# Query and key weights in another layout, eight modulation tiles in the dense layer, and plain loads of the rotary keys in a hybrid decoder step

## The diff under test

Four things are done. (1) The query weights come from memory with 128 columns for each head: 64 plain ones, the 32 rotary ones and the same 32 with their halves exchanged; odd heads have the rotary columns first, and VectorE rotates straight from PSUM, without a rotation product on TensorE. The key weights for the latent queries come already turned, 1 MB, two heads on the 128 rows, without turning on TensorE and copying by ScalarE. (2) The last eight of the 24 late modulation tiles go from the attention stage to the dense layer, one behind each of its pairs 1 to 8, and the dense loop is written out on three engines. (3) The token pages of sequences 2 and 3 are loaded by SP instead of GpSimd. (4) The rotary keys of the cache come by 64 plain loads, 32 on each of GpSimd and SP, instead of 16 gathers on GpSimd, and two pages that lie side by side take one product. Besides, the score parts of a sample group come in the order 1, 2, 0 instead of 2, 0, 1, with two waits placed between them.

The diff, cut to its core:

```diff
-ADA0, IN0, ADAR, ADA1, LAT, WO = 0, 8, 11, 27, 51, 55
-GU, DOWN = 59, 81
+ADA0, IN0, ADAR, ADA1, LAT, WO = 0, 8, 11, 27, 43, 47
+GU, DOWN = 51, 81
...
+    order = []
+    for j in range(FC // 2):
+        order += [("gate_up", 2 * j), ("gate_up", 2 * j + 1)]
+        if 1 <= j <= DC:
+            order.append(("ada", j - 1))
+    return order
...
-    wqb = latcache[:, 0:2, :, :].rearrange("p a b c -> p (a b c)")[:, 0:QC * H * QK].rearrange(
+    wqb = latcache[:, 0:3, :, :].rearrange("p a b c -> p (a b c)")[:, 0:QC * H * P].rearrange(
         "p (k n) -> p k n", k=QC)
...
-    wkT = sb("wkT", [64, 2, KVR], c=c1)
...
-    pages_all = sb("pages_all", [P, 2, NPG], I32, c=c1)
-    rope_rows = sb("rope_rows", [P, 2, NPG], I32, c=c1)
...
+    wkT = late[:, 0:H // 2 * KVR].rearrange("p (h r) -> p h r", h=H // 2)
...
+    def load_rope(eng, ids_, b, n):
+        rows = slice(32 * (b % 4), 32 * (b % 4) + 32)
+        return eng.dma_start(rope_page(b // 4, n)[rows, :], a["cache_k_rope"][ds(ids_[b][n], 1), :, :].rearrange("a r t -> (a r) t"))
...
+            sp.wait_ge(s["q_ready"], H)
+            for n in range(NPG):
+                load_rope(sp, sample_pages, b, n).then_inc(ring_ready[(LAT + b - 4) % NS], 16)
+        sp.wait_ge(s["s_done"], H)
+        sample_pages = page_ids(sp, range(2, NB - 1))
+        for n in range(NPG):
+            load_tokens(sp, sample_pages, 2, n).then_inc(lat_ready[2], 16)
+        sp.wait_ge(s["o_done"], H)
+        for n in range(NPG):
+            load_tokens(sp, sample_pages, 3, n).then_inc(lat_ready[3], 16)
...
-        with sp.Fori(0, 2) as i:
-            for j in range(4):
-                for w, src in enumerate((wg0, wu0)):
-                    fill8(GU + 2 * j + w, 256, one(src, i * 4 + j), i * NS)
-        for j in range(8, 11):
-            for w, src in enumerate((wg0, wu0)):
-                fill8(GU + 2 * j + w, 256, src[:, j, :])
+        for kind, i in ffn_order():
+            n = FFN_AT[kind, i]
+            if kind == "gate_up":
+                fill8(n, 256, (wg0, wu0)[i % 2][:, i // 2, :])
+            else:
+                sp.wait_ge(s["units"], unit(n - NS))
+                fill(n % NS, ring[:, n % NS, :], wada[1, :, i, 4096:6144])
         with sp.Fori(0, 2) as i:
...
-        g.dma_start(wqb, a["mla_w_qb"][0].rearrange("(c p) n -> p c n", p=P)).then_inc(s["pool_in"], 16)
-        for j in range(4):
-            g.dma_start(pages_all[32 * j:32 * j + 32, :, :], a["page_table"].rearrange("(u j) n -> j u n", j=4)[j].unsqueeze(0).to_broadcast(
-                [32, 2, NPG])).then_inc(s["rope_in"], 16)
+        g.dma_start(wqb, a["mla_w_qb"].rearrange("p (c n) -> p c n", c=QC)).then_inc(s["pool_in"], 16)
+        g.dma_start(wkT, a["mla_wk_turned"].rearrange("p (h r) -> p h r", h=H // 2)).then_inc(s["wkt_in"], 16)
...
-        def rope_keys(g_):
-            for n in range(NPG):
-                g.indirect_dma_start(out=rope_page(g_, n), out_offset=None, in_=a["cache_k_rope"].rearrange("a r t -> (a r) t"),
-                                     in_offset=bass.IndirectOffsetOnAxis(ap=rope_rows[:, g_, n:n + 1], axis=0)).then_inc(s["rope_in"], 16)
-        turned(2)
-        g.wait_ge(s["wk_turned"], H)
+        g.wait_ge(s["k_done"], H // 2)
+        turned(3)
         g.wait_ge(s["q_done"], H)
         turned(0)
         turned(1)
-        turned(3)
+        turned(2)
         g.wait_ge(s["q_ready"], H)
-        rope_keys(0)
-        g.wait_ge(s["rope_in"], 64 + 16 * NPG)
-        rope_keys(1)
+        for b in range(4):
+            sample_pages = page_ids(g, (b,))
+            for n in range(NPG):
+                load_rope(g, sample_pages, b, n).then_inc(s["rope_in"], 16)
         g.wait_ge(s["s_done"], DC)
         tokens(0)
         g.wait_ge(s["s_done"], H)
         tokens(1)
...
-        def head_back(h):
-            pe.wait_ge(s["q_copied"], h + 1)
-            if h:
-                pe.wait_ge(s["q_ready"], h)
-            else:
-                pe.wait_ge(s["ltok_copied"], 3)
-            mm(bank[4][64:96, 0:T], cst[64:96, C_ROT:C_ROT + ROPE], qT[64:96, h, :], start=True, stop=True).then_inc(s["q_rotated"], 1)
-            pe.wait_ge(s["wk_copied"], h + 1)
+        def sample_query(pair):
+            pe.wait_ge(s["q_copied"], 2 * pair + 2)
+            if pair == 0:
+                pe.wait_ge(s["wkt_in"], 16)
             for c in range(KC):
-                q0 = (c * H + h) * NB
-                m = mm(bank[7][:, q0:q0 + NB], wkT[:, h % 2, c * P:(c + 1) * P], qT[0:NOPE, h, TP:T], start=True, stop=True)
+                for u in range(2):
+                    rows, q0 = slice(64 * u, 64 * u + 64), (c * (H // 2) + pair) * NB
+                    m = mm(bank[(7, 6)[u]][:, q0:q0 + NB], wkT[rows, pair, c * P:(c + 1) * P], qT[rows, 2 * pair + u, TP:T], start=True, stop=True)
             m.then_inc(s["qlat_done"], 1)
...
+            if h >= 3:
+                pe.wait_ge(s["q_copied"], h - 2)
+                pe.wait_ge(s["q_ready"], h - 2)
             for k in range(QC):
-                m = mm(bank[h % 2][0:QK, 0:T], wqb[:, k, h * QK:(h + 1) * QK], projT[:, k, :], start=k == 0, stop=k == QC - 1)
+                m = mm(bank[QBANK[h % 3]][:, 0:T], wqb[:, k, h * P:(h + 1) * P], projT[:, k, :], start=k == 0, stop=k == QC - 1)
...
-            if h >= 1:
-                pe.wait_ge(s["wk_copied"], h)
-            for c in range(KC):
-                m = pe.transpose(bank[6][0:NOPE, c * P:(c + 1) * P], wkvb[:, c, h * P:h * P + NOPE], ident)
-            m.then_inc(s["wk_turned"], 1)
-            if h >= 1:
-                head_back(h - 1)
+                if h:
+                    sample_query(h // 2 - 1)
...
-        head_back(H - 1)
+        sample_query(H // 2 - 1)
...
-                pe.wait_ge(s["q_ready"], H + 1)
+                pe.wait_ge(s["q_ready"], H)
                 pe.wait_ge(s["k_copied"], H)
+                pe.wait_ge(s["kt_rope"], 1)
+                pe.wait_ge(s["kt_zeroed"], 1)
...
-            mm(b_[:, 0:TP], qT[0:QK, h, P:TP], kT[0:QK, h, :], start=True, stop=False, skip_group_check=True)
+            qk = slice(0, QK) if h % 2 == 0 else slice(0, P)
+            mm(b_[:, 0:TP], qT[qk, h, P:TP], kT[qk, h, :], start=True, stop=False, skip_group_check=True)
...
                 scores(h + 2)
-            t = DC + h
-            if t == 2 * DC:
+            if h == 0:
                 pe.wait_ge(s["ada_copied"], 6)
-            ada_tile(ADA1 + t, t % DC, bank[(3, 7, 3)[t // DC]])
-            if t % DC == 1:
-                ada1_turn(t // DC - 1)
+            if h % 2 == 0:
+                ada_tile(ADA1 + DC + h // 2, h // 2, bank[3])
+            if h == 1:
+                ada1_turn(0)
...
-        pe.wait_ge(s["ada_added"], 4)
+        pe.wait_ge(s["q_ready"], H + 2)
...
-            pe.wait_ge(s["rope_in"], 16 * (4 + NPG * (g_ + 1)))
-            for half in (2, 0, 1):
+            if g_ == 0:
+                pe.wait_ge(s["rope_in"], 16 * 4 * NPG)
+            for half in (1, 2, 0):
+                if g_ == 0 and half == 2:
+                    pe.wait_ge(s["ada_added"], 4)
+                if g_ == 0 and half == 0:
+                    pe.wait_ge(s["o_copied"], H // 2)
...
-                            for n in range(4):
-                                m = mm(out[:, n * PAGE:(n + 1) * PAGE], qpeT[rows, g_, :], rope_page(g_, 4 * half + n)[rows, :],
+                            for n in range(2):
+                                m = mm(out[:, 2 * n * PAGE:2 * (n + 1) * PAGE], qpeT[rows, g_, :], rope_pair(g_, 2 * half + n)[rows, :],
                                        start=False, stop=True, skip_group_check=True)
-                                if g_ and half == 1 and j == 3 and n == 2:
+                                if g_ and half == 0 and j == 3 and n == 0:
                                     m.then_inc(s["units"], 2 * (WO - LAT))
...
-        def gate_up(j, i=0):
+        keep_clock(bank[5], 4)
+        def gate_up(j):
             for w in range(2):
-                tl = GU + 2 * j + w
-                tile_ready(tl, i * 16)
+                tl = FFN_AT["gate_up", 2 * j + w]
+                tile_ready(tl)
...
+                ada_tile(FFN_AT["ada", j - 1], j - 1, bank[4])
+            if j == FC // 2 - 1:
+                ada_turn(5, bank[6][:, 0:144])
         pe.wait_ge(s["act_ready"], FC)
         for j in range(DC // 2):
             if j >= 2:
...
+                for c in range(DC):
+                    m = mm(bank[4 + c // 4][0:9, (c % 4) * P:(c % 4 + 1) * P], mod[:, 1, 5 * DC + c, :], ident, start=True, stop=True)
+                m.then_inc(s["gates_copied"], 1)
         for c in (DC - 2, DC - 1):
             square_sum(2, c)
...
-            v.wait_ge(s["q_rotated"], h + 1)
-            v.wait_ge(s["q_copied"], h + 1)
-            v.tensor_tensor(ropet[64:96, :], bank[4][64:96, 0:T], sin, ALU.mult)
-            link(v.tensor_tensor(qT[64:96, h, :], qT[64:96, h, :], cos, ALU.mult))
```

(162 more changed lines are left out.)

31 lines of the change are left out of this document (14 added, 17 removed).

## What the kernel has to compute

```python
D_MODEL, SEQ, DEC_BATCH, PAST_LEN, PAGE_SIZE = 1024, 256, 8, 1024, 128
MLA_HEADS, QK_NOPE, QK_ROPE, V_DIM, Q_RANK, KV_RANK, D_FF = 16, 64, 32, 64, 384, 256, 2816

def adaln(c, w, b):
    m = jax.nn.silu(c) @ w + b                    # w: 1024 x 6144 for each layer
    m = m.reshape(c.shape[0], 1, 6, D_MODEL)
    return [m[:, :, k] for k in range(6)]

def rope(x, pos):
    ...
    x1, x2 = xf[..., :half], xf[..., half:]
    return jnp.concatenate([x1 * cos - x2 * sin, x2 * cos + x1 * sin], axis=-1).astype(x.dtype)

def mla_project(h, q_off, w_in, q_g, kv_g, w_qb):
    ...
    q = (cq @ w_qb).reshape(b, l, MLA_HEADS, QK_NOPE + QK_ROPE)
    q_nope = q[..., :QK_NOPE]
    q_pe = rope(q[..., QK_NOPE:], pos)
    return q_nope, q_pe, ckv, kr

def mla_prompt(h, w_in, q_g, kv_g, w_qb, w_kvb, w_o):
    ...
    k = jnp.concatenate([kv[..., :QK_NOPE], jnp.broadcast_to(kr[:, :, None, :], (b, l, MLA_HEADS, QK_ROPE))], axis=-1)
    q = jnp.concatenate([q_nope, q_pe], axis=-1)
    o = causal_attention(q, k, kv[..., QK_NOPE:], 0)
    return o.reshape(b, l, MLA_HEADS * V_DIM) @ w_o, ckv, kr

def mla_sample(h, past_lat, past_rope, w_in, q_g, kv_g, w_qb, w_kvb, w_o):
    ...
    q_lat = jnp.einsum('bshd,rhd->bshr', q_nope, w[..., :QK_NOPE])
    ...
    o_lat = causal_attention(q, k, k_lat[:, :, None, :], t0)
    ...

def swiglu(h, wg, wu, wd):
    return (jax.nn.silu(h @ wg) * (h @ wu)) @ wd
```

## The kernel as it stood

| | before |
|---|---|
| time, median of 3 (us) | 1536.74 (1536.7 to 1538.36) |
| the profiled execution: its own time, its span (us) | 1547.43, 1545.7 |
| mean granted TensorE clock | 0.985 |
| TensorE matmuls busy | 1480.5 us (96%) |
| VectorE, ScalarE, GpSimd busy | 373.4, 258.7, 113.7 us |
| DMA | 463.25 MB, mean 300 GB/s |
| chain that ended last | PE 82%, DMA 11%, DVE 3% |

### Profiler output for the unedited kernel

The page is one execution under the profiler, slowest core; times in us unless marked ns, Lnnn a source line. Parts: engine busy times, 40 slices in busy tenths (PEclk is TensorE's granted clock), DMA queues, the critical chain, the costliest instruction groups (busy, mean ns, idle before and its releaser), DMA issues.

```text
span 1545.7 us, 24270 instructions
## 1 busy us (share of the span) xinstructions
PE 1480.5 (96%) x9896; PEld 878.8 (57%) x9896; DVE 373.4 (24%) x901; ACT 258.7 (17%) x586; POOL 113.7 (7%) x174
## 2 busy tenths in 40 slices
PE   6999888999999999999998999999999999999997
PEld 2544545788888888778886454543334334423332
DVE  2222532300000065644785100010000200010103
ACT  2222321200000032357604000000000100100001
POOL 1100652000000000010011000000000100010000
PEclk9999989999999999999999999999999999999999
DMA  9858989343334553482389999999999999999995
GB/s 372 329 219 358 365 257 324 121 163 145 129 103 148 192 197 113 140 297 96 116 311 375 366 366 397 390 410 409 418 417 419 404 419 416 419 404 420 417 418 212
DMA packets 100204, 463.25 MB, mean 300 GB/s; under 512 B 12046, under 2 KB 31275, under 8 KB 58453
## 3 DMA queue, kind: packets, MB, share of 16 engines
q1 hardware_dynamic: 86912, 419.46, 69.9%
q0 software_dynamic: 10672, 41.03, 7.8%
q10 hardware_dynamic: 2512, 1.23, 0.3%
HBM read 446.32 MB, written 15.55 MB: 299 GB/s over the span
## 4 chain that ended last, share of the span: by engine, by line
PE 82%; DMA 11%; DVE 3%; issue 1%; SPq 1%; ACT 1%; DVEq 0%
PE bank L1657 11%; PE bank L1175 11%; PE bank L1205 10%; PE bank L1707 5%; PE bank L1219 5%; PE bank L1550 5%; DMA ringx<-in_moe_w_up 4%; PE bank L1268 3%; DMA xT<-in_moe_w_up 3%; PE bank L915 3%; PE bank L1669 3%; PE bank L1565 2%; PE bank L1591 2%; DMA ringx<-in_moe_w_down 2%; DMA ring<-in_w_ada 2%; PE bank L1002 2%
## 5 line engine op out<-in xcount | busy, mean ns | idle before, releaser
L1657 PE MATMUL bank<-ring,hg 128*32 128x512 f32 (+1 forms) x1152 | 158.2, 563 | 5.1 <-DMA ring<-in_moe_w_up 3.0
L1205 PE MATMUL bank<-hT,ring 128*128 128x264 f32 x704 | 156.9, 386 | 0.3 <-ACT hT L1760 0.3
L1205 PEld LDWEIGHTS bank<-hT,ring 128*128 128x128 f32 x704 | 133.7, 190 | 23.4 <-issue 0.6
L1657 PE MATMUL bank<-ringx,hg 128*32 128x512 f32 (+1 forms) x768 | 116.9, 559 | 3.6 <-DMA xT<-in_moe_w_up 2.3
L1175 PE MATMUL bank<-hT,ring 128*128 128x264 f32 x512 | 117.8, 390 | 0.7 <-ACT hT L1760 0.4
L1175 PEld LDWEIGHTS bank<-hT,ring 128*128 128x128 f32 x512 | 97.9, 192 | 18.5 <-issue 1.2
L1657 PEld LDWEIGHTS bank<-ring,hg 128*32 128x32 f32 x1152 | 48.5, 111 | 84.2 <-issue 79.7
L1707 PE MATMUL bank<-ring,turnH 128*32 128x512 f32 x768 | 88.8, 603 | 2.2 <-DMA ring<-in_moe_w_down 2.2
L1219 PE MATMUL bank<-actT,ring 128*128 128x264 f32 x352 | 79.1, 386 | 0.6 <-DVE actT L2258 0.6
L2703 DVE TENSOR_TENSOR actX<-actX,bank 128x512 f32<-128x512 f32 (+1 forms) x18 | 10.8, 640 | 263.4 <-PE bank L1657 263.4
L1219 PEld LDWEIGHTS bank<-actT,ring 128*128 128x128 f32 x352 | 66.8, 190 | 12.4 <-DVE actT L2258 1.0
(11 more groups left out here) (597 smaller groups left out, 1977.6 us busy)
## 6 DMA issues: line engine op xcount, KB each, us to landing
ring<-in_moe_w_down SPq DMA_DIRECT2D x56, 1024.0 KB, 21.5
ring<-in_w_ada SPq DMA_DIRECT2D x48, 1024.0 KB, 10.7
ring<-in_moe_w_gate SPq DMA_DIRECT2D x31, 1024.0 KB, 13.3
ring<-in_moe_w_up SPq DMA_DIRECT2D x28, 1024.0 KB, 18.5
ring<-in_ssm_w_in SPq DMA_DIRECT2D x20, 1024.0 KB, 4.9
ringx<-in_moe_w_up SPq DMA_DIRECT2D x20, 1024.0 KB, 18.3
ringx<-in_moe_w_gate SPq DMA_DIRECT2D x19, 1024.0 KB, 16.7
ringx<-in_moe_w_down SPq DMA_DIRECT2D x13, 1024.0 KB, 20.3
```

The source lines that it names most:

```text
L1205: m = mm(bank[2 * w + q][:, 0:T], slot8(tl)[:, k, q * P:(q + 1) * P], hT[:, k, :], start=k == 0, stop=k == DC - 1)
L1657: m = mm(bank[2 * b_ + u][rows, 0:HALVES[g][u]], hg[:, k, rows], w[:, kk, 512 * u:512 * u + HALVES[g][u]], start=k == 0, stop=k == DC - 1, ...
```

## Forecast, written ahead of the run

The prediction took TensorE, never idle in the head stage and carrying the chain of waits, as the bound. Its terms, -13 -2 +1 +8 -8 -3 -3 = -20 us, gave 1517 us, range 1504 to 1528.

## On the chip

The kernel now needs 1.2% more time.

The changed kernel is slower. It takes 1557.45 us (median of 4, 1556.44 to 1559.85) against 1537.55 us before, a ratio of 1.0116 with a 95% interval of 1.0099 to 1.0133. That is 29 us above the upper end of the predicted range, and on the side to which the prediction gave 0.06.

What follows compares the result with a forecast made beforehand.

Steps and rivals of the forecast that it cites:

- the second group's rope products are hidden, and SP's 24 late loads stay as they are: Sample scores in attention: the second group's rope products hide under the token pages, whose 24 late SP loads stay unchanged.
- strongest rival: Dense-layer tiles stall on the ring; the shorter head stage waits for GpSimd's 32 rope and page loads: 1545 us; slower 0.06.
- 13 us off the head stage, and 2 for the latent products: Head stage: dropping rotation (0.56 us) and key turning (0.22) over sixteen heads saves 13 us; paired latent query products save 2.
- 13 + 2 - 1 for the head stage: Head stage: 13 us from dropped products, 2 from latent products, less 1 us for larger query weights and turned key weights.
- 2 + 1 for the sample scores: Sample scores: rope products half as many, twice as wide save 2 us; starting two score parts before the last copies saves 1.
- what leaves TensorE's chain in the head stage comes off the end: Head stage: TensorE is never idle and the chain of waits runs along it, so work removed there should shorten the total.
- eight tiles leave attention for 8 us and come back in the dense layer for 8 us: Eight modulation tiles at 1.00 us leave attention; the busy dense layer pays all 8 us, their transfers costing nothing.
- 3 us of fewer stalls: Attention stage: 8 MB less traffic from moving the tiles should shrink stalls of the 1.68 us kind, saving 3 us.

## Review

### Why the prediction was wrong

**The main cause: the page loads, which the prediction priced at nothing.** With all page loads put back as they were (but for the order of GpSimd's key pages), and the rest of the change kept, the kernel took 1529.13 us, against 1557.45 with them: they cost 28.3 us (27 to 28 by the ratios 0.9937 and 1.0116, each to the kernel before timed beside it). Of these, 15.8 us went when only the gathers were put back for the 64 plain rotary loads (1541.68 us), and the other 12.6 with the token pages of sequences 2 and 3 and with the page numbers that are read anew for each group; these two were not separated. The new loads on the kernel before, alone, made it 1590.08 us from 1538.24.

The mechanism is the time that an issuing engine needs for a list of small things in order. In the changed kernel SP issues or reads almost without rest from 143.8 to 246.6 us: key pages at 0.75 us each, rotary keys at 0.50, token pages at 0.52, register reads at 0.55, together 96 of the 103 us. GpSimd does so too, for the 68.9 us up to its last rotary load at 203.6 us, 27.8 of them with register reads. Meanwhile the DMA engines are busy for 0.39 (180 to 200 us) and 0.29 (200 to 220 us) of the time, and TensorE stands for 23.8 us in one wait for GpSimd's last rotary load. The Trainium skill (Trainium Kernel Development and Optimization, Key Constraints) says that DMAs of all queues run on the same 16 DMA engines and that issuing from several engines saves only the sequencer's issue time; here that issue time is what decides, as the 28.3 us show.

Taking away the reads of one engine from that list is not enough. With the reads placed early the kernel took 1554.08 us: GpSimd was done 34 us sooner, and TensorE waited 21.0 us for SP's rotary loads instead. The reads now held up the modulation tiles, these met the pages, and beside a DMA share of 1.02 to 1.10 SP needed 21.8 us for its first eight key pages instead of 8.0.

**The step "the second group's rope products are hidden, and SP's 24 late loads stay as they are".** They stayed, but 48 loads more were put on the same queue, 32 rotary ones and 16 token pages, and 72 reads of page numbers, where the kernel before has SP make 32 reads, before its late modulation tiles. The prediction looked at the products that use the pages and not at the issue of the loads. Its strongest rival named GpSimd's loads and gave 1545 us. It was right that TensorE would wait for GpSimd's last rotary load, but it left out SP and the reads.

**The step "13 us off the head stage, and 2 for the latent products".** The stage shrank by more: in the changed kernel the prompt scores start at 137.4 us, before at 157.8, 20.4 us. The latent query products were mis-sized: in pairs they take TensorE 4.9 us instead of 9.7. Where the page numbers are read early, as before, TensorE waits for modulation tiles and the scores start at 142.7 us, 15 us sooner. But it isn't what TensorE does that then sets the end. With the page loads as before and the tiles left in the attention stage, which leaves the new weight layouts, the new order of the score parts and the paired rotary products, the prediction's terms give 17 us (13 + 2 - 1 for the head stage, 2 + 1 for the sample scores). The kernel took 1542.44 us, ratio 1.0014: the 15 us became a wait of 22.9 us for key pages, at a DMA share of 1.05 to 1.09. That what leaves TensorE's chain in the head stage comes off the end is the step that failed; the chain of waits of before went along TensorE because TensorE and the transfers were both full, and only the one that came last was in it.

**The step "eight tiles leave attention for 8 us and come back in the dense layer for 8 us".** The dense layer paid 9.6 us (its first stage takes 167.1 us for 157.5; 8.0 are the tiles, 0.8 the turning of the last rows). Attention gave back 21.4 us: the dense layer starts at 271.0 us with the tiles moved and at 292.4 with them in place, with the old loads in both. The prediction had 8 us of products and 3 us of fewer stalls. In time the move is worth 13.3 us (1529.13 against 1542.44). The tiles' 8.4 MB were its larger part: at the 374 GB/s of the full DMA engines they take 22 us (an estimate), and the key pages wait behind them. In the dense layer the share of 0.44 had room for them, as the prediction said: TensorE has no wait for a tile there.

**The sum.** The prediction was 1517 us: 28 us less ahead of the dense layer and 8 more in it. With the page loads as before, the attention side gave 295.1 - 271.0 = 24 us where 28 were forecast, the dense layer took 9.6 for 8, and behind it 2.6 us more were lost, of which 2.0 in the down projection, where the eight gate products now stand (82.9 us for 80.9). That makes -11.9 us of span, and 0.9937 in the timed runs. So the rest of the sum was 8 us too good, and the loads turned it by 28 us more. That the attention side came near its 28 us is luck: the new layouts and products brought the dense layer's start forward by 2.7 us (292.4 for 295.1) where the prediction had 17, and the tiles by 21.4 where it had 11.

What stays open: the 12.6 us of reads and token pages were not divided, nor the 15.8 us between SP's and GpSimd's rotary loads. The new order of the score parts, the paired rotary products and GpSimd's new order of key pages were in every run but the kernel before and the new loads on it, and were not measured by themselves; in the chain sixteen paired products take 1.02 us at a granted clock of 1.00, where 32 single ones took 2.67 at 0.89; the prediction had 1.5.

### What to carry to other kernels

Count what each issuing engine has to issue in a stretch, reads of page numbers into registers too, multiply by the distance of two starts in the trace, and compare with the length of the stretch: that is a bound of its own, beside the DMA share. Moving such a list ahead of other loads on the same queue only helps if the transfers that it delays still find room. Where TensorE and the DMA engines are both near full, the chain of waits shows one of them; work taken from that one comes off the end only as far as the other allows. Replacing one gather by four plain loads can be the dearer form even if it moves the same bytes.

### What the runs showed of the hardware

- A read of a page number into a register holds the queue for 0.55 us (0.27 us of it the load itself), as long as the issue of a load of 128 KB of tokens (0.52 us) and longer than that of a rotary page of 16 KB (0.50 us). The Trainium skill (DMA: Bandwidth & Descriptors, Latency and other measured facts) gives about 600 ns as the floor of such a register load. The 0.55 us from start to start lie near it, the 0.27 us of the load alone below.
- GpSimd starts a gather of one page of rotary keys for four sequences every 1.25 us. Four plain loads stand for it: eight of them take GpSimd 4.47 us, so four take 2.2 us.
- 32 such reads ahead of the ring's loads leave the DMA engines at a share of 0.37 from 100 to 125 us in the kernel before and of 0.45 with the reads early, against 0.88 in the kernel after, which reads them later. TensorE lives on the tiles in the ring and is busy for 25.00 of these 25 us; with the reads early it waits 3.5 us for modulation tiles in all.
- The time of an issue isn't constant: eight key pages took SP 21.8 us with the reads early, amid 65 us of full DMA engines (125 to 190 us, 1.02 to 1.10), 8.0 us in the kernel after near the end of 35 us of full engines (125 to 160 us, 1.02 to 1.11), and 5.8 us later in that kernel at a share of 0.53 (191.5 to 197.4 us).
